# HGRN key panels first with level products between the later panels, mixer weights in 4 KB runs, and the first gates' exponential ahead of the last query pair

## Chip and metric

One core of a Trainium2 chip runs the whole kernel in one launch. The metric is device time of one execution in microseconds (us), the median of several. The engines are PE (TensorE), DVE (VectorE), ACT (ScalarE), POOL (GpSimd) and SP (SyncE); SP, ACT and POOL issue DMA transfers, which all run on the core's 16 DMA engines.

## What is computed

Four residual layers on 256 tokens of 1,024 features, float32. Each layer is a token mixer and then an expert retrieval (PEER). Layers 0 and 3 use HGRN, layer 1 dilated attention, layer 2 retention.

```python
for layer in range(DEPTH):                       # DEPTH = 4
    h = _rmsnorm(x, mix_norm[layer])
    x = x + mixer[layer % 3](h)                  # HGRN2, dilated attention, retention
    h = _rmsnorm(x, ffn_norm[layer])
    x = x + _peer_ffn(h, pk_w_q[layer], pk_keys[layer], pk_u[layer], pk_v[layer])

# HGRN2:  q, f, i, g = split(h @ w_in); forget = lb + (1 - lb) * sigmoid(f); k = (1 - lb) * sigmoid(-f)
#         gated linear recurrence of silu(q), k, i with log(forget); o = rmsnorm(o) * silu(g); o @ w_out
# PEER:   for each token and each of 8 heads the best 16 of 128*128 experts (top_k of sums of two key scores)
#         gate = softmax(top_s); act = gelu(h . u[idx]); out = sum over the 128 of gate * act * v[idx]
```

PEER gathers, for each token, 128 rows of `pk_u` and 128 of `pk_v`, 4 KB each.

## The kernel before

The 256 tokens are two tiles of 128 (partitions), so there are eight turns (layer and tile). The program lays the PEER gathers of turn T (called the background) beside the mixer and the queries of turn T+1 (the foreground); turn 0's foreground runs alone at the start, and turn 7's gathers run alone at the end.

A turn has 256 beats, one gather of 128 rows (512 KB) each, issued by POOL (L544) into a ring of 16 rows: 32 `u`, then `v` and `u` in turn, then the last 32 `v`. DVE takes the dot product of each `u` row with the hidden vector (L1137). Of the `v` rows, PE adds three in four into PSUM through a diagonal matrix that ACT makes (L565, L876), and DVE the fourth (L1143). A ring row is free for beat b+16 when its product of beat b is done.

Each engine runs one list in order. `at(beat)` lays the background instructions up to that beat before what follows, and `beats_of` says at which beat each foreground step stands. An instruction that waits for another engine therefore holds up the background products behind it on its engine, and through the ring POOL's gathers.

Weights come as panels of 2 MB through two slots (`wring`), issued by SP (L498) in the order of `panels_of`; the panel two places on is issued when PE has used up its slot. A panel is all 1,024 input rows by 512 columns, so a DRAM run is 2 KB. PE multiplies a panel by 32 matmuls (by feature, L626) or 8 (by token, L632) into one of two PSUM banks (`PP`); ACT empties it. Each shows twice that number of instructions in the trace, as do all these float32 matmuls.

HGRN has eight input panels: 0 and 1 are q, 2 and 3 the forget gate (from which keys and decay come), 4 and 5 values, 6 and 7 the output gate. From panels 2 and 3 DVE and ACT make the forget gate, its logarithm and its running sums; then seven levels follow, each with differences (DVE), an exponential (ACT), products (DVE), 8 matmuls (PE, L658) and a selection from PSUM (DVE, L1273). In the text, n counts levels from 0.

After the mixer come four query pairs (`queries`), each one weight panel, a transposition of keys and a score matmul. DVE picks the experts of pairs 0 and 1 in the foreground (`route_keys`, `route_pairs`, `route_rows`; about 5 us each), and those of pairs 2 and 3 in the next turn's background ("late", beats 34 to 64). `exponents` is ACT's exponential of the gates of a pair, `gates` DVE's division by their sum, at L1478, which waits for it.

Of the kernel before, what the change touches and what calls it, by code (L numbers as in the profile page):

```python
# [148 lines left out]

def panels_of(turn):  # L150

    kind = turn // TILES % 3
    first = [("in", j) for j in range((8, 9, 12)[kind])]
    out = [("out", 0), ("out", 1)] if kind != 2 else [("out", 0, 0), ("out", 0, 1), ("out", 1, 0), ("out", 1, 1)]
    return first + out + [("query", j) for j in range(PAIRS)]


def pp_uses(turn):
# [3 lines left out]
    if kind == 0:  # L162
        out += [("self", f) for f in range(2)]
        out += [("level", n, f) for n in range(len(LEVELS)) for f in range(2)]
# [65 lines left out]
def beats_of(turn):  # L230
# [3 lines left out]
    if kind == 0:  # L234
        for j in range(8):
            b["in", j] = 9 + 6 * j
        b |= {"sig": 33, "forget": 34, "ln": 38, "log": 40, "self": 57, "self_take": 59}
        for n in range(len(LEVELS) + 1):
            at = 60 + 8 * n
            b |= {("diff", n): at - 4, ("exp", n): at - 2, ("prod", n): at, ("pair", n): at + 2, ("pick", n): at + 5}  # L240
        b |= {"o": 124, "o_take": 126, "o_sum": 128, "o_root": 129, "y": 130, "y_turn": 133, "y_take": 135}
        b |= {("out", 0): 137, ("out", 1): 143, ("rest", 0): 142, ("rest", 1): 148}
        q, step, scale = 160, 8, 1.15
    elif kind == 1:
        for j in range(9):
            b["in", j] = 9 + 9 * j
        for h in range(HEADS):
# [6 lines left out]
    else:  # L254
# [6 lines left out]
        b |= {("out", 0, 0): 130, ("out", 0, 1): 136, ("rest", 0): 141}  # L261
        b |= {("out", 1, 0): 142, ("out", 1, 1): 148, ("rest", 1): 153}
# [35 lines left out]
def trunk(nc, A, out):  # L298
    ctx = ExitStack()
    with ctx:  # L300
# [83 lines left out]
        pair_ready = sem("pair_ready")  # L384
        att_ready = sem("att_ready")
# [79 lines left out]
        def _(sp):  # L465
# [3 lines left out]
            halves = [0]  # L469
            used = {}  # L470

            def source(name):
# [3 lines left out]
                if what == "in":  # L476
                    return w_i.rearrange("(k p) (n c) -> n p k c", p=P, c=PANEL)[rest[0]], KT
                if what == "query":
                    return A["pk_w_q"][turn // TILES].rearrange("(k p) (n c) -> n p k c", p=P, c=PANEL)[rest[0]], KT
                kt = 4 if turn // TILES % 3 == 1 else KT  # L480
                view = w_o.rearrange("(h k p) (n c) -> n h p k c", p=P, k=kt, c=PANEL)
                return view[rest[0], rest[1] if len(rest) > 1 else 0], kt

            for n, name in enumerate(W_ORDER):
                slot, _ = W_N[name]
                if n >= 2:
                    before = W_ORDER[n - 2]
                    if before[1] == "out" and len(before) > 3 and before[3] == 0:
                        sp.wait_ge(half_used, used[before])
                    else:  # L490
                        ps, use = PP_N[before[:3]]
                        sp.wait_ge(pp_full[ps], use + 1)
                if name[1] == "out" and len(name) > 3 and name[3] == 0:
                    halves[0] += 1
                    used[name] = halves[0]
                src, kt = source(name)
                dst = wring[:, slot, 0:kt * PANEL].rearrange("p (k c) -> p k c", k=kt)
                sp.dma_start(dst, src).then_inc(w_in[slot], 16)  # L498
# [51 lines left out]
        def _(pe):  # L550
# [54 lines left out]
            def weight(name, kt=KT):  # L605
# [3 lines left out]
                return wring[:, slot, 0:kt * PANEL].rearrange("p (k c) -> p k c", k=kt)  # L609
# [8 lines left out]
            def panel(name, beat, by_feature):  # L618

                at(beat)  # L620
                w = weight(name)
# [12 lines left out]

            def hgrn(T, B):
# [15 lines left out]
                for n in range(len(LEVELS)):  # L651
                    at(B["pair", n])
                    pe.wait_ge(pair_ready, due(pair_ready))
                    for f in range(2):
# [5 lines left out]
                        last.then_inc(full, 1)  # L660
                n = len(LEVELS)
# [927 lines left out]
```

## Time and profile before

| what | value |
|---|---|
| median of 3 runs | 3535.53 us (3532.17 to 3535.86) |
| the profiled execution's own time | 3529.78 us |
| its span, first to last instruction | 3527.9 us |
| busy share PE, DVE, ACT, POOL | 77%, 68%, 20%, 58% |
| bytes moved | 1353.23 MB, 384 GB/s over the span |

Times in the profile are microseconds from the span's start. PE's matmuls are pipelined, so a busy PE is not a PE at its peak. The DMA share is the mean busy share of the 16 engines; where packets of two transfers overlap on an engine it reads slightly above 1.

### The profile page before, as it was taken

The numbers are of one execution on the slowest core, as the hardware profiler recorded it, in microseconds if no ns is written. First come the engines' busy times: TensorE is split into PE (matmuls) and PEld (weight loads), VectorE is DVE, ScalarE is ACT, GpSimd is POOL, SyncE is SP. The second block draws the span as 40 slices with busy tenths as digits, with TensorE's granted clock in tenths as the row PEclk, the third lists the DMA queues.
The fourth block names the chain that finished last, engine by engine and source line by source line (L and its number), as shares of the span: only waits on it lengthen the run. The fifth ranks groups of instructions, "written<-read, shape, count | busy, mean of one in ns | idle before, by whom it ended". The sixth has DMA issues, their size and how long they took to land.

```text
span 3527.9 us, 29457 instructions
## 1 busy us (share of the span) xinstructions
PE 2715.2 (77%) x9449; PEld 1480.0 (42%) x9449; DVE 2408.9 (68%) x5053; ACT 703.6 (20%) x1436; POOL 2044.6 (58%) x2062
## 2 busy tenths in 40 slices
PE   7668788678877887787876888877878687883668
PEld 5564344334533345443354433544435443441223
DVE  3489856886569765784557835577966688668764
ACT  2122212222112221111111111122221122210111
POOL 0055755657565674755547546464764747647776
PEclk9789989898998999899998899998989899997889
DMA  7299999999999999999999999999999999989999
GB/s 272 84 366 402 409 400 372 404 404 409 398 394 402 406 403 402 392 401 403 405 397 360 401 402 406 398 363 401 407 402 392 384 401 409 401 317 401 397 409 369
DMA packets 431095, 1353.23 MB, mean 384 GB/s; under 512 B 35376, under 2 KB 35616, under 8 KB 430944
## 3 DMA queue, kind: packets, MB, share of 16 engines
q0 software_dynamic: 295280, 1074.26, 77.6%
q1 hardware_dynamic: 129712, 262.22, 19.7%
q10 hardware_dynamic: 5952, 14.88, 1.3%
q8 instruction: 78, 1.28, 0.1%
q14 instruction: 73, 0.60, 0.0%
HBM read 1350.17 MB, written 1.05 MB: 383 GB/s over the span
## 4 chain that ended last, share of the span: by engine, by line
DMA 39%; PE 26%; DVE 16%; POOL 12%; issue 6%; ACT 1%; DVEq 0%; SPq 0%; PEldq 0%; ACTq 0%; POOLq 0%
DMA ring<-in_pk_v,idx 24%; POOL ring L544 12%; PE VA L565 10%; PE PP L626 8%; DMA wring<-in_hg_w_in 7%; DVE ring L1137 5%; PE PP L632 4%; DMA ring<-in_pk_u,idx 4%; DMA wring<-in_rt_w_in 2%; PE PP L701 2%; DMA wring<-in_rt_w_out 1%; DMA wring<-in_pk_w_q 1%; PE PP L809 1%; DVE acc L1143 1%; DVE nidx L1408 1%
## 5 line engine op out<-in xcount | busy, mean ns | idle before, releaser
L565 PE MATMUL VA<-ring,diag 128*128 128x512 f32 x3072 | 1559.2, 650 | 483.4 <-DMA ring<-in_pk_v,idx 480.8
L1137 DVE CUSTOM_DVE_ANT_0 ring<-ring,HP 128x1024 f32<-128x1024 f32 x1024 | 1229.8, 1218 | 561.3 <-DMA ring<-in_pk_u,idx 547.0
L544 POOL DMA_INDIRECT ring<-in_pk_v,idx x1024 | 1026.9, 1003 | 886.2 <-PE VA L565 439.6
L544 POOL DMA_INDIRECT ring<-in_pk_u,idx x1024 | 1011.8, 988 | 581.2 <-issue 260.3
L565 PEld LDWEIGHTS VA<-ring,diag 128*128 128x128 f32 x3072 | 590.3, 204 | 1296.9 <-DMA ring<-in_pk_v,idx 668.3
L626 PE MATMUL PP<-hT,wring 128*128 128x128 f32 x3584 | 454.2, 291 | 102.0 <-DMA wring<-in_hg_w_in 55.7
L626 PEld LDWEIGHTS PP<-hT,wring 128*128 128x128 f32 x3584 | 449.3, 207 | 137.7 <-DMA wring<-in_hg_w_in 49.9
L876 ACT ACTIVATE diag<-ident,act_v 128x128 f32<-128x128 f32 x768 | 277.2, 394 | 933.1 <-PE VA L565 722.9
L1143 DVE SCALAR_TENSOR_TENSOR acc<-ring,act_v,acc 128x1024 f32<-128x1024 f32 x256 | 328.6, 1284 | 195.9 <-DMA ring<-in_pk_v,idx 188.7
L632 PE MATMUL PP<-wring,hT 128*128 128x512 f32 x800 | 374.2, 624 | 54.2 <-DMA wring<-in_hg_w_in 26.9
L632 PEld LDWEIGHTS PP<-wring,hT 128*128 128x128 f32 x800 | 159.4, 202 | 268.4 <-issue 194.7
L915 ACT ACTIVATE fg<-TP 128x512 f32<-128x512 f32 (+1 forms) x83 | 46.8, 564 | 447.1 <-PE TP L601 425.4
L1478 DVE TENSOR_REDUCE stat<-gate 128x2 f32<-128x32 f32 x32 | 5.8, 181 | 144.3 <-ACT gate L888 144.3
L601 PE MATMUL TP<-ident,hn 128*128 128x128 f32 x128 | 27.5, 386 | 98.5 <-DVE hn L1175 98.5
L658 PE MATMUL PP<-fg 128*128 128x128 f32 x448 | 67.8, 315 | 25.1 <-DVEq L1112 25.1
L1137 DVE DVE_READ_ACCUMULATOR2_ANT act_v<- 128x1 f32 x1024 | 84.0, 82 | 0.0
L658 PEld LDWEIGHTS PP<-fg 128*128 128x128 f32 x448 | 65.2, 227 | 40.7 <-DVEq L1112 32.3
L601 PE MATMUL TP<-ident,fg 128*128 128x128 f32 x320 | 53.2, 292 | 23.5 <-DVEq L1112 12.4
L809 PE MATMUL PP<-wring,fg 128*128 128x512 f32 x128 | 61.9, 640 | 11.7 <-DMA wring<-in_rt_w_out 11.7
L601 PEld LDWEIGHTS TP<-ident,hn 128*128 128x128 f32 x128 | 22.7, 202 | 110.1 <-DVE hn L1175 96.5
L868 ACT ACT_TABLE_LOAD x51 | 65.4, 1283 | 0.9
L601 PEld LDWEIGHTS TP<-ident,fg 128*128 128x128 f32 x320 | 41.4, 151 | 51.5 <-issue 20.3
(206 smaller groups left out, 1665.8 us busy)
## 6 DMA issues: line engine op xcount, KB each, us to landing
wring<-in_hg_w_in SPq DMA_DIRECT2D x32, 2048.0 KB, 19.7
wring<-in_pk_w_q SPq DMA_DIRECT2D x32, 2048.0 KB, 20.4
wring<-in_rt_w_in SPq DMA_DIRECT2D x24, 2048.0 KB, 20.4
wring<-in_at_w_in SPq DMA_DIRECT2D x18, 2048.0 KB, 20.4
wring<-in_hg_w_out SPq DMA_DIRECT2D x8, 2048.0 KB, 22.1
ring<-in_pk_u,idx POOLq DMA_INDIRECT x1024, 14.1
ring<-in_pk_v,idx POOLq DMA_INDIRECT x1024, 14.2
wring<-in_rt_w_out SPq DMA_DIRECT2D x8, 2048.0 KB, 20.3
```

The source lines that it names most:

```text
L544: pool.indirect_dma_start(ring[:, r, :], None, src, bass.IndirectOffsetOnAxis(ap=idx[:, turn % TILES, n:n + 1], axis=0), element_offset=tu ...
L565: last = pe.matmul(VA[:, c * PANEL:(c + 1) * PANEL], diag[:, (done - 1) % DIAGS, :], ring[:, beat % RING, c * PANEL:(c + 1) * PANEL], star ...
L601: last = pe.transpose(TP[0:b.shape[-1], slot, j * P:j * P + b.shape[0]], b, ident[0:b.shape[0], 0:b.shape[0]])
L626: last = pe.matmul(ps[:, o * P:(o + 1) * P], w[:, k, o * P:(o + 1) * P], hT[:, k, :], start=(k == 0), stop=(k == KT - 1))
L632: last = pe.matmul(ps, hT[:, k, :], w[:, k, :], start=(k == 0), stop=(k == KT - 1))
L658: last = pe.matmul(ps[:, j * P:(j + 1) * P], HE[n % 3][:, c:c + P], HE[n % 3][:, c:c + P], start=True, stop=True)
L701: last = pe.matmul(ps, HYT[:, k, :], w[:, k, :], start=(k == 0), stop=(k == KT - 1))
L809: last = pe.matmul(ps, RYT[:, half * KT + k, :], w[:, k, :], start=(half == 0 and k == 0), stop=(half == 1 and k == KT - 1))
L868: act.activation(act_v[:, t, mine_], act_v[:, t, mine_], ACT.Gelu).then_inc(gelu_ready, 1)
L876: act.activation(diag[:, (done - 1) % DIAGS, :], ident[:, :], ACT.Copy, scale=act_v[:, t, n:n + 1]).then_inc(diag_ready, 1)
L1137: dve.tensor_tensor_reduce(ring[:, r, :], ring[:, r, :], HP[:, :], 1.0, 0.0, ALU.mult, ALU.add, act_v[:, t, n:n + 1]).then_inc(u_used, 1)
L1143: dve.scalar_tensor_tensor(acc[:, :], ring[:, r, :], act_v[:, t, n:n + 1], acc[:, :], ALU.mult, ALU.add).then_inc(vd_used, 1)
```

## The change

Three edits.

First, the weight transfers. Input panels of all mixers come in pairs: a transfer brings 512 input rows by 1,024 columns (4 KB runs, still 2 MB), and two of them make two panels. PE adds the first half of the rows into both PSUM banks, then the second half (`wide`). The output weights are cut by rows alone (`wide_out`). HGRN's panels 4 to 7, attention's ninth panel and the query panels stay as they were. Of a tile's transfers, HGRN has 6 in 4 KB runs (4 in, 2 out) over four turns, attention 9 over two, retention 16 over two: 74 transfers of 2 MB (2,097,152 bytes). All bytes stay, and so do all matmuls; attention's output, two transfers of 1 MB, is now one of 2 MB.

Second, HGRN's order. The panels of the forget gate (2 and 3) come first, then 0 and 1. Panels 4 to 7 follow the matmuls of levels 1, 2, 4 and 5. The levels begin at beat 45 instead of 60 and are 9 beats apart instead of 8 (beats before the factor 1.15). ACT now copies the output gate from PSUM and takes its silu in one instruction after the levels; DVE waits for that (`g_ready`).

Third, the gates of pair 0: ACT takes their exponential ahead of the last query pair instead of after it. DVE's division for pair 0 moves behind `route_pairs` of pair 1, at 26 beats after the start of its route instead of 17; so does pair 1's to 26.

Attention's and retention's steps after a panel get new beats, since two panels now end together.

```diff
+HG_ORDER = (2, 3, 0, 1, 4, 5, 6, 7)
+HG_AFTER = {1: 4, 2: 5, 4: 6, 5: 7}
...
 def panels_of(turn):
 
     kind = turn // TILES % 3
-    first = [("in", j) for j in range((8, 9, 12)[kind])]
-    out = [("out", 0), ("out", 1)] if kind != 2 else [("out", 0, 0), ("out", 0, 1), ("out", 1, 0), ("out", 1, 1)]
+    first = [("in", g, half) for g in ((1, 0), range(4), range(6))[kind] for half in range(2)]
+    if kind == 0:
+        first += [("narrow", j) for j in range(4, 8)]
+    if kind == 1:
+        first += [("last",)]
+    out = [("out", half) for half in range((2, 1, 4)[kind])]
     return first + out + [("query", j) for j in range(PAIRS)]
...
     if kind == 0:
-        for j in range(8):
-            b["in", j] = 9 + 6 * j
-        b |= {"sig": 33, "forget": 34, "ln": 38, "log": 40, "self": 57, "self_take": 59}
+        for n, j in enumerate(HG_ORDER[:4]):
+            b["in", j] = 9 + 7 * n
+        b |= {"forget": 24, "ln": 28, "log": 30, "self": 41, "self_take": 43}
         for n in range(len(LEVELS) + 1):
-            at = 60 + 8 * n
+            at = 45 + 9 * n
+            if n in HG_AFTER:
+                b["in", HG_AFTER[n]] = at + 3
...
-        b |= {("gate", j): first + 14, ("gates", j): first + 17}
+        b |= {("gate", j): first + 14, ("gates", j): first + 26}
...
                 if what == "in":
-                    return w_i.rearrange("(k p) (n c) -> n p k c", p=P, c=PANEL)[rest[0]], KT
+                    wide = w_i[:, 0:4096] if turn // TILES % 3 == 1 else w_i
+                    return wide.rearrange("(h k p) (n c) -> n h p k c", p=P, k=4, c=D)[rest[0], rest[1]]
...
+            def wide(T, g, B, by_feature):
+
+                for half in range(2):
+                    at(B["in", 2 * g + half])
+                    w = weight((T, "in", g, half))
+                    for b in range(2):
+                        if half == 0:
+                            ps, full = take(T, "in", 2 * g + b)
+                        else:
+                            slot, _ = PP_N[T, "in", 2 * g + b]
+                            ps, full = PP[:, slot, :], pp_full[slot]
+                        for k in range(0 if by_feature else 4):
+                            last = pe.matmul(ps, hT[:, 4 * half + k, :], w[:, k, b * PANEL:(b + 1) * PANEL],
+                                             start=(half == 0 and k == 0), stop=(half == 1 and k == 3),
+                                             skip_group_check=True)
...
+                        if half:
+                            last.then_inc(full, 1)
+                    if half == 0:
+                        last.then_inc(half_used, 1)
...
             def hgrn(T, B):
                 t = T % TILES
                 HV = HV1 if t else HV0
-                for j in range(8):
-                    panel((T, "in", j), B["in", j], j < 4)
+                for g in (1, 0):
+                    wide(T, g, B, True)
...
+                    if n in HG_AFTER:
+                        panel((T, "in", HG_AFTER[n]), B["in", HG_AFTER[n]], False)
...
                 for j in range(PAIRS):
                     quads = slice(4 * j, 4 * j + 4)
+                    if j == PAIRS - 1:
+                        at(B["gate", 0])
+                        exponents(T, 0)
...
-                for j in range(2 if T else 1):
-                    at(B["gate", j])
-                    exponents(T, j)
+                if T:
+                    at(B["gate", 1])
+                    exponents(T, 1)
...
                     route_keys(T, j)
                     at(B["route", j, 1])
                     route_pairs(T, j)
+                    if j:
+                        at(B["gates", 0])
+                        gates(T, 0)
                     at(B["route", j, 2])
                     route_rows(T, j)
-                    at(B["gates", j])
-                    gates(T, j)
+                last = 1 if T else 0
+                at(B["gates", last])
+                gates(T, last)
```

PE in turn 0's foreground, which runs with no gathers beside it, before: four panels by feature (L626), four by token (L632), then the products of keys with queries (L649), all seven levels (L658) and the output steps.

```order
L626 MATMUL PP<-hT,wring 128x128 x128
L632 MATMUL PP<-wring,hT 128x512 x32
L649 MATMUL PP<-fg 128x128 x8
L658 MATMUL PP<-fg 128x128 x56
L683 MATMUL PP<-keep,fg 128x128 x8
L601 MATMUL TP<-ident,fg 128x128 x8
L701 MATMUL PP<-wring,fg 128x512 x16
```

PE at the same place now, where L684 is two wide pairs (panels 2 and 3, then 0 and 1), L730 the keys with queries, L739 the levels and L663 a panel by token.

```order
L684 MATMUL PP<-hT,wring 128x128 x128
L730 MATMUL PP<-fg 128x128 x8
L739 MATMUL PP<-fg 128x128 x16
L663 MATMUL PP<-wring,hT 128x512 x8
L739 MATMUL PP<-fg 128x128 x8
L663 MATMUL PP<-wring,hT 128x512 x8
L739 MATMUL PP<-fg 128x128 x16
L663 MATMUL PP<-wring,hT 128x512 x8
L739 MATMUL PP<-fg 128x128 x8
L663 MATMUL PP<-wring,hT 128x512 x8
L739 MATMUL PP<-fg 128x128 x8
L766 MATMUL PP<-keep,fg 128x128 x8
```

The first four panels' matmuls stand as before; each of the other four now stands behind a level's, and the levels follow on the first four.

DVE in turn 1's queries, before: the end of `route_rows` of pair 0 (L1459), three dot products (two rows each at L1137), the gates of pair 0 (L1478 to L1480) and the first step of `route_keys` of pair 1 (L1405).

```order
L1459 SCALAR_TENSOR_TENSOR idx<-small 128x32
L1137 ISA ring,act_v<-ring,HP 128x1024
L1137 ISA act_v 128x1
L1143 SCALAR_TENSOR_TENSOR acc<-ring,act_v,acc 128x1024
L1137 ISA ring,act_v<-ring,HP 128x1024
L1137 ISA act_v 128x1
L1137 ISA ring,act_v<-ring,HP 128x1024
L1137 ISA act_v 128x1
L1478 TENSOR_REDUCE stat<-gate 128x2
L1479 RECIPROCAL stat<-stat 128x2
L1480 TENSOR_TENSOR gate<-gate,stat 128x32
L1405 MAX val<-fg 128x8 x4
```

DVE now, a little later in the same turn: `route_pairs` of pair 1 (up to L1498), one dot product (L1203), then the gates of pair 0 (L1546 to L1548).

```order
L1493 TENSOR_TENSOR cand<-val 128x512
L1469 MAX small<-cand 128x8 x2
L1472 MAX_INDEX small<-small,cand 128x8 x2
L1476 MATCH_REPLACE cand<-small,cand 128x256 x2
L1469 MAX small<-cand 128x8 x2
L1472 MAX_INDEX small<-small,cand 128x8 x2
L1498 TENSOR_TENSOR gate<-small 128x32
L1203 ISA ring,act_v<-ring,HP 128x1024
L1203 ISA act_v 128x1
L1546 TENSOR_REDUCE stat<-gate 128x2
L1547 RECIPROCAL stat<-stat 128x2
L1548 TENSOR_TENSOR gate<-gate,stat 128x32
```

The gates of pair 0 moved behind two steps of pair 1's route and four dot products.

ACT in the same turn, before: scores of pair 2 (`later<-TP`), keys and query of pair 3 (L915, L1062), scores of pair 3, and then the exponentials of pairs 0 and 1 (L888); L876 makes diagonals for the background.

```order
L915 ACTIVATE later<-TP 128x512
L876 ACTIVATE diag<-ident,act_v 128x128
L915 ACTIVATE fg<-TP 128x512
L876 ACTIVATE diag<-ident,act_v 128x128
L1062 ACTIVATE fg<-PP 128x512
L876 ACTIVATE diag<-ident,act_v 128x128
L915 ACTIVATE later<-TP 128x512
L888 ACT_TABLE_LOAD
L888 ACTIVATE gate<-gate 128x32
L876 ACTIVATE diag<-ident,act_v 128x128 x2
L888 ACTIVATE gate<-gate 128x32
```

ACT now, with L970 and L1128 for those copies, L943 for the exponential and L931 for the diagonals.

```order
L970 ACTIVATE later<-TP 128x512
L943 ACT_TABLE_LOAD
L943 ACTIVATE gate<-gate 128x32
L931 ACTIVATE diag<-ident,act_v 128x128
L970 ACTIVATE fg<-TP 128x512
L931 ACTIVATE diag<-ident,act_v 128x128
L1128 ACTIVATE fg<-PP 128x512
L931 ACTIVATE diag<-ident,act_v 128x128
L970 ACTIVATE later<-TP 128x512
L931 ACTIVATE diag<-ident,act_v 128x128 x2
L943 ACTIVATE gate<-gate 128x32
```

The exponential of pair 0 moved from behind the last pair's copies to ahead of them; that of pair 1 stayed behind.

## Rows read from the trace of the kernel before

**Rows 1.** The page: span, two DMA queues with their share, the chain's engines, a gather's landing.

```profile
span 3527.9 us, 29457 instructions
...
q0 software_dynamic: 295280, 1074.26, 77.6%
q1 hardware_dynamic: 129712, 262.22, 19.7%
...
DMA 39%; PE 26%; DVE 16%; POOL 12%; issue 6%; ACT 1%; DVEq 0%; SPq 0%; PEldq 0%; ACTq 0%; POOLq 0%
...
ring<-in_pk_v,idx POOLq DMA_INDIRECT x1024, 14.2
```

**Rows 2.** Windows: us from:to, length, busy us (instructions) by engine, clock, DMA share, GB/s.

```profile
80.00:140.00 60.00, 34.17 (x160) 28.98 (x159) 36.29 (x51) 14.28 (x16) 0.00 (x0) 0.66 0.12 45
240.00:340.00 100.00, 80.40 (x289) 46.78 (x290) 97.04 (x237) 31.68 (x55) 55.61 (x55) 0.91 1.03 401
360.00:440.00 80.00, 63.04 (x223) 32.61 (x224) 66.42 (x103) 24.13 (x42) 61.01 (x61) 0.96 1.03 409
2403.00:2473.40 70.40, 56.53 (x177) 30.20 (x176) 59.48 (x168) 18.52 (x29) 28.15 (x29) 0.90 1.03 401
```

**Rows 3.** The same view at the ends of the seven overlapped turns.

```profile
560.00:620.00 60.00, 48.59 (x111) 20.75 (x112) 35.45 (x91) 12.10 (x27) 34.07 (x33) 0.91 0.96 359
1000.00:1040.00 40.00, 35.59 (x83) 15.41 (x81) 22.00 (x33) 6.38 (x15) 30.86 (x31) 1.00 0.99 381
1400.00:1440.00 40.00, 33.55 (x73) 14.71 (x74) 29.62 (x66) 8.27 (x18) 27.68 (x25) 0.91 0.98 374
1840.00:1900.00 60.00, 48.85 (x117) 20.60 (x116) 34.63 (x90) 12.89 (x26) 34.46 (x33) 0.97 0.91 336
2300.00:2360.00 60.00, 44.95 (x96) 17.96 (x96) 42.42 (x101) 10.21 (x23) 39.79 (x37) 0.96 0.94 344
2720.00:2760.00 40.00, 34.50 (x73) 14.37 (x74) 27.13 (x53) 7.95 (x18) 28.88 (x27) 0.92 0.92 332
3120.00:3200.00 80.00, 54.96 (x153) 25.19 (x151) 47.54 (x110) 11.01 (x26) 47.40 (x44) 0.90 0.82 300
```

**Rows 4.** Waits of the whole span: who for whom, us in total, times, longest.

```profile
POOL ring L544 <- DVE act_v L1137: 296.1, 210, 20.4
...
DVE stat L1478 <- ACT gate L888: 144.3, 8, 22.2
```

**Rows 5.** DVE's timeline at the end of the fifth gather turn.

```profile
2300.64 0.19 DVE L1478 TENSOR_REDUCE stat<-gate 128x2 f32<-128x32 f32 x1 [22.18 <-ACT gate L888]
```

**Rows 6.** POOL's timeline: the first gather, and the same turn's end.

```profile
187.70 1.02 POOL L544 DMA_INDIRECT ring<-in_pk_u,idx  x1 [180.75 <-DVE idx L1459]
...
2302.78 0.94 POOL L544 DMA_INDIRECT ring<-in_pk_v,idx  x1 [20.14 <-DVE act_v L1137]
```

**Rows 7.** PE's timeline of the start: panels (16 or 64 instructions each), then levels.

```profile
19.55 16.35 PE L626 MATMUL PP<-hT,wring 128*128 128x128 f32 x128 [7.14 <-DMA wring<-in_hg_w_in]
36.68 14.56 PE L626 MATMUL PP<-hT,wring 128*128 128x128 f32 x128 [0.78 <-DMA wring<-in_hg_w_in]
...
67.18 14.03 PE L632 MATMUL PP<-wring,hT 128*128 128x512 f32 x32 [0.83 <-DMA wring<-in_hg_w_in]
...
85.72 2.05 PE L658 MATMUL PP<-fg 128*128 128x128 f32 x16 [2.67 <-DVEq L1112]
...
112.74 3.78 PE L658 MATMUL PP<-fg 128*128 128x128 f32 x16 [2.31 <-DVEq L1112]
...
124.79 2.93 PE L683 MATMUL PP<-keep,fg 128*128 128x128 f32 x16 [2.24 <-DVEq L1112]
```

**Rows 8.** DVE's timeline of the start: the gate chain's first, level 0's first difference, a selection.

```profile
52.50 1.22 DVE L1211 TENSOR_TENSOR fg<-fg,lb 128x1024 f32<-128x1024 f32 x1 [28.88 <-ACT fg L942]
...
66.45 0.69 DVE L1241 TENSOR_TENSOR fg<-fg 128x512 f32<-128x512 f32 x1
...
87.20 1.60 DVE L1273 COPY_PREDICATED fg<-table,PP 128x512 f32<-128x512 int32 x2
```

More of the change, by code:

```diff
@@ L162, in pp_uses @@
     if kind == 0:
+        out = out[2:4] + out[0:2]
         out += [("self", f) for f in range(2)]
-        out += [("level", n, f) for n in range(len(LEVELS)) for f in range(2)]
+        for n in range(len(LEVELS)):
+            out += [("level", n, f) for f in range(2)]
+            if n in HG_AFTER:
+                out += [("in", HG_AFTER[n])]
         if t:
@@ L384, in trunk @@
         pair_ready = sem("pair_ready")
+        g_ready = sem("g_ready")
         att_ready = sem("att_ready")
@@ new lines, in wide_out @@
+            def wide_out(T, B, y, first):
+                halves = (2, 1, 4)[T // TILES % 3]
+                for half in range(halves):
+                    at(B["out", half])
+                    w = weight((T, "out", half))
+                    first(half)
+                    for b in range(2):
+                        if half == 0:
+                            ps, full = take(T, "out", b)
+                        else:
+                            slot, _ = PP_N[T, "out", b]
+                            ps, full = PP[:, slot, :], pp_full[slot]
+                        for k in range(4):
+                            last = pe.matmul(ps, y[:, 4 * half + k, :], w[:, k, b * PANEL:(b + 1) * PANEL],
+                                             start=(half == 0 and k == 0), stop=(half == halves - 1 and k == 3),
+                                             skip_group_check=True)
+                        if half == halves - 1:
+                            last.then_inc(full, 1)
+                    if half < halves - 1:
+                        last.then_inc(half_used, 1)
@@ L760, in attention @@
                 turn_to((T, "y", 0), [AO[:, j * P:(j + 1) * P] for j in range(4)])
[L761 to L769 removed]
+                wide_out(T, B, AYT, lambda half: taken_tp(T, "y", 0))
             def retention(T, B):
                 t = T % TILES
[L773 to L775 removed]
+                for g in range(6):
+                    wide(T, g, B, g < 2)
+                    if g == 3:
                         at(B["att"])
@@ L798, in retention @@
                     turn_to((T, "y", h), [RO[:, h, j * P:(j + 1) * P] for j in range(4)])
-                for c in range(2):
-                    for half in range(2):
-                        at(B["out", c, half])
-                        w = weight((T, "out", c, half))
-                        if c == 0:
-                            taken_tp(T, "y", 2 * half)
-                            taken_tp(T, "y", 2 * half + 1)
-                        if half == 0:
-                            ps, full = take(T, "out", c)
-                        for k in range(KT):
-                            last = pe.matmul(ps, RYT[:, half * KT + k, :], w[:, k, :], start=(half == 0 and k == 0),
-                                             stop=(half == 1 and k == KT - 1))
-                        last.then_inc(full if half else half_used, 1)
+                wide_out(T, B, RYT, lambda half: taken_tp(T, "y", half))
             def queries(T, B):
```

139 lines of the change are left out of this document (73 added, 66 removed).

## Prediction

> **What bounds the kernel now.** I first read the page. The span is 3527.9 us, and the longest part of the chain that ended last is DMA, 39% [rows 1]. The two large queues, POOL's gathers (q0) and SP's weights (q1), hold the 16 engines for 77.6% and 19.7% of the span, 97.3% together [rows 1]. So for most of the time the DMA engines are the bound, and a change pays where it takes load from them or fills time in which they have none.
>
> Then I read windows, to see where they are not full. Their columns after the length are PE, PEld, DVE, ACT and POOL. Full stretches show a DMA share of 1.03. With weights beside the gathers they move 401 GB/s, with gathers alone 409 [rows 2]. In the latter POOL is at its own limit too: 61 gathers in 80 us, 61.0 us busy, and 0.3 us between two of them. No row tells the two limits apart there; both give 409.
>
> Not full are the start and the ends of the turns. At the start no gather runs before 187.70 us, since POOL waits for DVE's first indices [rows 6]; from 80 to 140 us the DMA engines move only 45 GB/s [rows 2]. At the ends of the seven overlapped turns the windows fall to 300 to 381 GB/s [rows 3]. Against 402 they lose length times (1 - rate / 402): 6.4, 2.1, 2.8, 9.9, 8.7, 7.0 and 20.3 us, together 57.
>
> The waits name the cause of these dips. DVE waits eight times for ACT's exponential of the gates, 144.3 us in all [rows 4], one time in turn 0 and once in each later foreground. In the timeline such a wait lasts 22.18 us, to 2300.64 [rows 5]; POOL, which needs the dot products queued behind it on DVE, then issues its next gather at 2302.78 after 20.14 us [rows 6]. The ring runs empty and fills again over some 40 us. In the last of the seven no weights are left to load, so it loses most.
>
> **The start.** Only turn 0's foreground counts here, without gathers beside it. Before, PE ends its last panel at 67.18 + 14.03 = 81.21 and begins level 0 at 85.72, 4.5 us later [rows 7]. Now level 0 needs four panels. By two the forget gate's are in, at 19.55 + 16.35 = 35.9, and q's at 36.68 + 14.56 = 51.24 [rows 7]. The gate chain on DVE began 1.3 us behind its panels, at 52.50, and reached its first difference at 66.45 [rows 8]; from 37.2 it reaches that at 51.1, so it is not late. Level 0 can begin at 51.24 + 4.5 = 55.7, 30 us earlier.
>
> From level 0 to the output step took 124.79 - 85.72 = 39.1 us [rows 7]. Four panels now stand in between, 14.03 / 2 = 7.0 us each, 28 us. Cover: PE idled 2.31 us before a level for DVE's selection and products [rows 7], which the panel ahead of four levels now fills, 9 us. The levels took 3.78 us where the first took 2.05 [rows 7]; the granted clock of 80 to 140 us was 0.66 [rows 2], a mixture of its two levels. If the panels keep it up, four levels save 7 us more. So 28 - 9 - 7 = 12 us are added, and the first gather comes 30 - 12 = 18 us earlier. Bounds: if the levels stay slow, 11 us; if the panels too run at half the clock, 14 us each, a loss of 17 us; if all five slow levels speed up and their DVE work hides, a gain of 22. Panels and levels now follow each other with little idle time, as the panels did up to 81 us, so I take **-17 us**.
>
> **The transfers.** 74 transfers of 2.097 MB, 155 MB, go from 2 KB to 4 KB runs. Two readings give the price of a byte. By the page q1 takes 19.7 / 262.22 = 0.0751% of the span per MB and q0, whose rows are 4 KB, 77.6 / 1074.26 = 0.0722% [rows 1]. The difference over 155 MB is 0.45% of the span, 16 us. By the windows: POOL issued 55 gathers of 0.524 MB in 100 us at 401 GB/s and 29 in 70.4 us [rows 2], so weights were 28% and 46% of the bytes. If gathers move at 409, weights alone move at 382 or 392, and 155 MB at 409 instead save 27 or 16 us. I take **-20 us**, with 0 as the lower bound, for no mixer panel in 4 KB runs stands in the trace, and 27 as the upper. The cover to lose is none: these bytes lie where the share is 1.03.
>
> The Trainium skill speaks against this term: "DMA: Bandwidth & Descriptors", section "Specifications", puts line rate at runs of 512 bytes and more, so that 2 KB would be as good as 4 KB. By that page the term is 0 and the sum 20 us higher. The two rates of the windows and the two costs of the page of the profile disagree with it by 4 to 7%.
>
> **The turn ends.** The exponential of pair 0 now stands ahead of the last pair's copies on ACT, and DVE asks for it after two more steps of pair 1's route. It needs `route_pairs` of pair 0, long done. DVE therefore no longer stops there, and POOL's 20 us go with it. What is late next is the exponential of pair 1: it stands behind the last pair's scores on ACT as both did before, but DVE comes to it 27 beats after its old stop, over 30 us of gathers at 1.3 us, against waits of at most 22 [rows 4]. So the seven dips of 57 us go but for what DVE's own load leaves. In the last overlapped turn 16 beats at 409 GB/s last 20.5 us. An earlier stretch of 70.4 us with 29 gathers and two late routes kept DVE busy 59.5 us [rows 2], 2 us a beat, and the two routes here are such work. I leave 7 us and take **-50 us**. Bounds: 25, if another wait takes half, and 57. The first of the eight waits, in turn 0, gives nothing: POOL was filling the empty ring.
>
> **The three HGRN turns under gathers** (turns 1, 6 and 7). DVE is nearly full there already: 97.0 of 100 us and 59.5 of 70.4 [rows 2]. Two levels move in, each two differences and two products of 0.69 us and a selection of 1.60 [rows 8], 8.7 us, and level 0's first step, 3 us; the gate chain's 6 us move ahead of this stretch. So DVE has about 65 us of work. The loads of three panels, 6.3 MB or 15.7 us at 401, move out behind it, so DMA has 70.4 - 15.7 = 54.7. The 10 us between are covered by rows that land ahead: a gather lands after 14.2 us [rows 1], 11 at 1.3 us are under way, and the ring has 16, so 5 or 6.4 us at least. That leaves 3.6 us a turn, 11 in all; with no cover it is 30, with all rows as cover 0. I take **+10 us**. Attention and retention keep the beats of their loads; their steps wait for a pair and not a panel, within the ring's cover, and I cost them at 0. The larger silu on ACT is hidden by PE's output step.
>
> **Sum.** -17 - 20 - 50 + 10 = -77 us against the profiled execution's 3529.8, so 3452.8. The median of the runs is 5.7 us above that execution, which gives **3458 us**.
>
> **Rivals.**
> The wait moves instead of going: DVE still stops at the ends of turns, at pair 1's gates or for PE, and half the dips stay. For: DVE did wait at every turn. Against: the 27 beats. +25 us, 3483.
> The 4 KB runs bring nothing, because the engines are limited by bytes and not by packets: then 401 would come from something else that runs beside the weights. 3478. "DMA: Bandwidth & Descriptors" of the Trainium skill would have it so.
> All goes to its upper bound: -22 - 27 - 57 + 0 = -106, 3430.
> Slower: the panels between levels block PE. In turns 1, 6 and 7 twelve panels now stand where only gathers ran, 360 to 440 us and its likes. There PE was already busy 63 of 80 us [rows 2]. While a panel (7.0 us) and the next level (2 to 3.8) run, no `v` product is done, and POOL needs them. If nothing hides them they cost 12 x 10 = 120 us in place of the 10, 3568. It decides against the change once a panel costs more than 87 / 12 = 7.2 us, so only if a whole panel is exposed. Against it: the 5 rows of cover, 6.4 us.
>
> **How the numbers follow.** My forecast has 0.53 (own range 3440 to 3478), the moved wait 0.20, no gain of 4 KB 0.10, all upper bounds 0.09, the blocking panels 0.08. The range of 3425 to 3500 holds the first four and leaves out the last and the ends of the others. About 0.2%, 7 us, can be told from no change. Faster 0.90; the far end of the second and the near end of the last give 0.03 for the same; slower 0.07.
>
> **What would show it.** Right: the first gather near 171 us; DVE's wait for ACT at the gates close to 0 and the windows at turn ends near 400 GB/s; stretches with mixer weights at 405 or more. Wrong: PE's panels between the levels at 14 us at the start; a new wait of DVE or POOL above 10 us at beats 215 to 245; windows below 390 GB/s in the first 130 beats of turns 1, 6 and 7. The forecast fails most if DVE, which has the least room of all engines there, cannot take up the levels.

## The result, and the profile after

The changed kernel takes **3499.8 us** (median of 4 runs, 3497.3 to 3504.3), the kernel before 3534.1 (4 runs): ratio 0.9907, 95% interval 0.9895 to 0.9919. It is faster, but by 34 us where 77 were forecast, so at the upper edge of the range of 3425 to 3500. The profiled execution has a span of 3496.1 us. Line numbers have moved: dot products from L1137 to L1203, gathers from L544 to L575, PE's products with `v` from L565 to L596, levels from L658 to L739, panels between them on L663, selections from L1273 to L1339, gates from L1478 to L1546.

The page answers to [rows 1]:

```profile
span 3496.1 us, 29417 instructions
...
q0 software_dynamic: 295280, 1074.26, 77.8%
q1 hardware_dynamic: 91792, 262.22, 19.4%
...
ring<-in_pk_v,idx POOLq DMA_INDIRECT x1024, 17.5
```

The same bytes go out in 37,920 packets less on q1, and the two queues still hold the engines for 97.2% of the span. A gather of `v` rows now lands after 17.5 us.

**The start.** POOL's first gather and DVE's gates of turn 0 (to [rows 6]), then on PE the second pair of panels, level 0, a panel, a level, a panel and the last step before the output (to [rows 7]):

```profile
169.34 1.02 POOL L575 DMA_INDIRECT ring<-in_pk_u,idx  x1 [162.38 <-DVE idx L1523]
```

```profile
174.75 0.18 DVE L1546 TENSOR_REDUCE stat<-gate 128x2 f32<-128x32 f32 x1 [5.68 <-ACT gate L943]
```

```profile
34.84 14.73 PE L684 MATMUL PP<-hT,wring 128*128 128x128 f32 x128 [0.26 <-DMA wring<-in_hg_w_in]
...
54.84 2.95 PE L739 MATMUL PP<-fg 128*128 128x128 f32 x16 [2.36 <-DVEq L1178]
...
63.68 8.20 PE L663 MATMUL PP<-wring,hT 128*128 128x512 f32 x16
...
80.69 2.01 PE L739 MATMUL PP<-fg 128*128 128x128 f32 x16
...
97.66 7.11 PE L663 MATMUL PP<-wring,hT 128*128 128x512 f32 x16
...
108.86 2.05 PE L766 MATMUL PP<-keep,fg 128*128 128x128 f32 x16 [2.25 <-DVEq L1178]
```

Level 0 begins at 54.84, 30.9 us earlier; panels between levels last 7.1 to 8.3 us and the levels behind them 2.0 where the slow ones took 3.78. That last step comes 15.9 us earlier, the first gather 18.4.

**The turn ends.** Three of the seven windows of [rows 3], moved to where these ends now lie, and the two waits of [rows 4]:

```profile
553.00:613.00 60.00, 51.97 (x147) 25.20 (x146) 29.71 (x58) 11.98 (x25) 39.10 (x39) 0.91 1.03 409
2258.00:2318.00 60.00, 52.67 (x150) 25.40 (x151) 30.68 (x68) 12.36 (x24) 39.79 (x39) 0.97 1.03 410
3075.00:3155.00 80.00, 77.53 (x296) 43.56 (x295) 53.70 (x134) 17.17 (x39) 51.90 (x53) 0.98 1.03 407
```

```profile
POOL ring L575 <- DVE act_v L1203: 288.5, 240, 7.9
...
DVE stat L1546 <- ACT gate L943: 5.7, 1, 5.7
```

The windows that fell to 359, 344 and 300 GB/s are full. DVE's wait of 144.3 us is down to 5.7, all of it in turn 0, and POOL waits for a dot product 7.9 us at most, not 20.4.

**The HGRN turns under gathers.** Here the time went. Two kernels over the same 96 beats (31 to 127) of the sixth gather turn (turn 5's gathers, beside the HGRN of turn 6), in windows of beats 31 to 47, 47 to 63, 63 to 79 and 79 to 127; columns as in [rows 2]. The kernel before:

```profile
2403.00:2450.50 47.50, 36.69 (x136) 21.82 (x135) 37.06 (x95) 11.48 (x18) 18.27 (x18) 0.89 1.03 401
2450.50:2473.40 22.90, 19.85 (x43) 8.38 (x42) 22.42 (x74) 7.04 (x11) 9.87 (x11) 0.93 1.03 401
2473.40:2500.10 26.70, 22.81 (x80) 12.32 (x79) 24.93 (x46) 7.88 (x14) 19.25 (x19) 0.96 1.03 401
2500.10:2562.10 62.00, 49.54 (x164) 25.74 (x162) 55.41 (x86) 15.93 (x27) 47.67 (x48) 0.91 1.03 409
```

The changed kernel:

```profile
2373.90:2406.60 32.70, 25.05 (x109) 15.65 (x108) 31.79 (x94) 5.79 (x12) 17.87 (x18) 0.90 1.03 403
2406.60:2437.40 30.80, 13.04 (x40) 7.41 (x40) 29.04 (x83) 5.65 (x11) 15.93 (x15) 0.79 0.75 261
2437.40:2468.40 31.00, 24.57 (x69) 12.85 (x68) 23.75 (x44) 5.99 (x10) 11.39 (x13) 0.82 0.63 223
2468.40:2541.00 72.60, 63.86 (x184) 31.07 (x182) 52.72 (x81) 17.89 (x30) 50.10 (x50) 0.93 1.03 408
```

In the second window DVE is busy 29.0 of 30.8 us, with the late route of pair 3 and the first two levels, and DMA runs at 261 GB/s: POOL issues 15 gathers there, and SP no load between 2385.0 and 2457.5. In the third DMA is emptier still, 223 GB/s. Over that window as a whole no engine is full, DVE being idle 7 us and PE 6. But DVE is busy 21.0 of the 22 us up to 2459.4 and idle only then, so the engines wait for one another in turn. The timelines of DVE, PE and POOL show how:

```profile
2443.45 0.19 DVE L1523 SCALAR_TENSOR_TENSOR idx<-small 128x32 uint32<-128x32 f32 x1
...
2447.92 1.61 DVE L1339 COPY_PREDICATED fg<-table,PP 128x512 f32<-128x512 int32 x2
...
2465.29 0.74 DVE L1339 COPY_PREDICATED fg<-table,PP 128x512 f32<-128x512 int32 x1 [5.84 <-PE PP L739]
```

```profile
2436.02 3.78 PE L739 MATMUL PP<-fg 128*128 128x128 f32 x16 [13.34 <-DVEq L1178]
...
2448.86 8.63 PE L663 MATMUL PP<-wring,hT 128*128 128x512 f32 x16 [6.34 <-DVEq L1340]
2457.33 7.03 PE L596 MATMUL VA<-ring,diag 128*128 128x512 f32 x16
2464.20 1.95 PE L739 MATMUL PP<-fg 128*128 128x128 f32 x16
```

```profile
2459.48 0.93 POOL L575 DMA_INDIRECT ring<-in_pk_v,idx  x1 [13.49 <-PE VA L596]
```

Read them as one chain. DVE ends the rows of pair 3's late route at 2443.6 and so comes to its selection only at 2447.92. The selection frees the PSUM buffer for which PE's next panel has waited 6.34 us; in the program the panel stands at its level's beat + 3 and the selection at + 5, so PE asks first. The panel lasts 8.63 us, and through the wait and the panel the products with `v` stand behind it in PE's queue. POOL cannot reuse their ring rows and issues nothing for 13.49 us. The next level stands behind those products in turn, and now DVE waits for it, 5.84 us. (L1178 and L1340, with a q behind the engine, are empty instructions by which DVE signals.) The clock adds to it: PE had waited 13.34 us before the level at 2436.02, which took 3.78 us, with a granted clock of 0.50 from 2430 to 2440, the lower of its two levels (1.2 GHz); the level at 2464.20 took 1.95, with 1.00 from 2460 to 2470. What the clock costs by itself no run shows. POOL stops in the same way once in each of the other two turns:

```profile
326.06 0.94 POOL L575 DMA_INDIRECT ring<-in_pk_v,idx  x1 [13.58 <-PE VA L596]
...
2882.50 0.94 POOL L575 DMA_INDIRECT ring<-in_pk_v,idx  x1 [13.72 <-PE VA L596]
```

Over the whole span, of the changed kernel:

```profile
DVE fg L1339 <- PE PP L739: 61.1, 27, 6.1
PE PP L739 <- DVEq L1178: 59.3, 9, 13.3
...
PE PP L663 <- DVEq L1340: 28.8, 6, 6.3
```

and of the kernel before, where DVE's wait for a level was never over 1.0 us:

```profile
PE PP L658 <- DVEq L1112: 25.1, 10, 4.0
...
DVE fg L1273 <- PE PP L658: 8.4, 11, 1.0
```

SP's queue shows the same from the side of the loads (start, time and count of a group of issues). Before, four HGRN loads leave in the 47 us from 2404.89; after, four take 108.69 us, since a later panel's load waits until PE has used the panel two before it:

```profile
2404.89 46.97 SPq L498 DMA_DIRECT2D wring<-in_hg_w_in  x4
```

```profile
2365.05 108.69 SPq L529 DMA_DIRECT2D wring<-in_hg_w_in  x4
```

### The profile page after: what moved, and what is told of

The parts are those of the page before. It is cut to its first block, busy times and chain, and to the rows that moved or that the text cites. A ratio compares the mean times of both kernels' runs of the same rounds, so it can differ in the third digit from the quotient of the medians.

```text
span 3496.1 us, 29417 instructions
## 1 busy us (share of the span) xinstructions
PE 2700.8 (77%) x9449; PEld 1474.6 (42%) x9449; DVE 2410.8 (69%) x5053; ACT 694.5 (20%) x1427; POOL 2039.2 (58%) x2062
## 4 chain that ended last, share of the span: by engine, by line
DMA 40%; PE 25%; DVE 19%; POOL 10%; issue 6%; ACT 0%; DVEq 0%; SPq 0%; POOLq 0%; PEldq 0%
DMA ring<-in_pk_v,idx 26%; PE VA L596 13%; DMA ring<-in_pk_u,idx 12%; POOL ring L575 10%; DVE ring L1203 7%; PE PP L663 4%; PE PP L657 3%; PE PP L708 2%; DVE acc L1209 1%; DMA wring<-in_pk_w_q 1%; PE PP L678 1%; DVE nidx L1472 1%; DVE small L1472 1%; PE PP L739 1%; DVE small L1469 1%
## 5 line engine op out<-in xcount | busy, mean ns | idle before, releaser
L596 PE MATMUL VA<-ring,diag 128*128 128x512 f32 x3072 | 1562.2, 652 | 522.8 <-DMA ring<-in_pk_v,idx 489.3
L1203 DVE CUSTOM_DVE_ANT_0 ring<-ring,HP 128x1024 f32<-128x1024 f32 x1024 | 1230.7, 1219 | 629.4 <-DMA ring<-in_pk_u,idx 616.2
L575 POOL DMA_INDIRECT ring<-in_pk_v,idx x1024 | 1028.4, 1004 | 809.9 <-PE VA L596 459.1
L575 POOL DMA_INDIRECT ring<-in_pk_u,idx x1024 | 1004.8, 981 | 630.8 <-issue 254.3
L596 PEld LDWEIGHTS VA<-ring,diag 128*128 128x128 f32 x3072 | 595.8, 205 | 1330.9 <-issue 675.7
L931 ACT ACTIVATE diag<-ident,act_v 128x128 f32<-128x128 f32 x768 | 282.7, 395 | 982.4 <-PE VA L596 801.8
L657 PEld LDWEIGHTS PP<-hT,wring 128*128 128x128 f32 x2048 | 239.9, 194 | 36.0 <-issue 21.1
L657 PE MATMUL PP<-hT,wring 128*128 128x128 f32 x2048 | 241.8, 278 | 8.3 <-DMA wring<-in_pk_w_q 5.2
L684 PE MATMUL PP<-hT,wring 128*128 128x128 f32 x1536 | 202.4, 299 | 47.6 <-DMA wring<-in_hg_w_in 26.0
L684 PEld LDWEIGHTS PP<-hT,wring 128*128 128x128 f32 x1536 | 200.6, 216 | 58.3 <-DMA wring<-in_hg_w_in 22.1
L663 PE MATMUL PP<-wring,hT 128*128 128x512 f32 x288 | 141.4, 648 | 29.1 <-DVEq L1340 28.8
L970 ACT ACTIVATE fg<-TP 128x512 f32<-128x512 f32 (+1 forms) x83 | 46.9, 565 | 494.0 <-PE TP L632 472.3
L708 PE MATMUL PP<-wring,fg 128*128 128x512 f32 x288 | 127.5, 596 | 1.5 <-issue 1.5
L739 PE MATMUL PP<-fg 128*128 128x128 f32 x448 | 67.7, 315 | 59.3 <-DVEq L1178 59.3
L663 PEld LDWEIGHTS PP<-wring,hT 128*128 128x128 f32 x288 | 59.4, 210 | 107.9 <-issue 107.9
L739 PEld LDWEIGHTS PP<-fg 128*128 128x128 f32 x448 | 65.0, 225 | 74.1 <-DVEq L1178 65.9
L632 PE MATMUL TP<-ident,hn 128*128 128x128 f32 x128 | 26.1, 371 | 80.9 <-DVE hn L1241 80.9
L1339 DVE COPY_PREDICATED fg<-table,PP 128x512 f32<-128x512 int32 x56 | 41.0, 732 | 64.9 <-PE PP L739 61.1
L708 PEld LDWEIGHTS PP<-wring,fg 128*128 128x128 f32 x288 | 54.8, 191 | 70.2 <-issue 70.2
## 6 DMA issues: line engine op xcount, KB each, us to landing
wring<-in_hg_w_out SPq DMA_DIRECT2D x8, 2048.0 KB, 14.5
ring<-in_pk_v,idx POOLq DMA_INDIRECT x1024, 17.5
wring<-in_rt_w_out SPq DMA_DIRECT2D x8, 2048.0 KB, 14.5
```

The source lines that it names most:

```text
L575: pool.indirect_dma_start(ring[:, r, :], None, src, bass.IndirectOffsetOnAxis(ap=idx[:, turn % TILES, n:n + 1], axis=0), element_offset=tu ...
L596: last = pe.matmul(VA[:, c * PANEL:(c + 1) * PANEL], diag[:, (done - 1) % DIAGS, :], ring[:, beat % RING, c * PANEL:(c + 1) * PANEL], star ...
L657: last = pe.matmul(ps[:, o * P:(o + 1) * P], w[:, k, o * P:(o + 1) * P], hT[:, k, :], start=(k == 0), stop=(k == KT - 1))
L663: last = pe.matmul(ps, hT[:, k, :], w[:, k, :], start=(k == 0), stop=(k == KT - 1))
L684: last = pe.matmul(ps[:, o * P:(o + 1) * P], w[:, k, c:c + P], hT[:, 4 * half + k, :], start=(half == 0 and k == 0 and o == 0), stop=(half ...
L708: last = pe.matmul(ps, y[:, 4 * half + k, :], w[:, k, b * PANEL:(b + 1) * PANEL], start=(half == 0 and k == 0), stop=(half == halves - 1 a ...
```

## The experiments

All times are medians of 4 runs; the kernel before ran again beside them, 3530.2 us with e1 to e4, 3532.8 with e5 to e8 and 3535.4 with e9 and e10, and the ratio is to those; "lost" is DMA time lost in beats 47 to 95 of the three HGRN turns under gathers, worked out from windows of 16 beats as length times (1 - rate / 409) (for the changed kernel 18.0 + 25.5 + 17.0; the kernel before loses 2.8). As the kernel before differs by up to 5 us between these groups, so small a difference between runs of two groups tells nothing.

| kernel | us | ratio to before, interval | lost, us |
|---|---|---|---|
| changed kernel | 3499.8 | 0.9907, 0.9895 to 0.9919 | 60.5 |
| e1, old order in turns 1, 6, 7 | 3450.6 | 0.9771, 0.9751 to 0.9791 | 0.3 |
| e2, panel 4 beats later | 3480.1 | 0.9858, 0.9837 to 0.9878 | 37.6 |
| e3, late route of pair 3 later | 3456.5 | 0.9786, 0.9766 to 0.9807 | 12.1 |
| e4, gates as before | 3557.7 | 1.0073, 1.0052 to 1.0094 | not worked out |
| e5, old order everywhere | 3468.9 | 0.9817, 0.9801 to 0.9833 | not worked out |
| e6, 2 KB runs | 3513.2 | 0.9944, 0.9927 to 0.9961 | not worked out |
| e7, e2 and e3 together | 3455.2 | 0.9784, 0.9768 to 0.9800 | 9.5 |
| e8, before with the gates alone | 3495.3 | 0.9897, 0.9880 to 0.9913 | not worked out |
| e9, levels later | 3468.4 | 0.9810, 0.9794 to 0.9826 | 32.0 |
| e10, levels and panels later | 3456.6 | 0.9779, 0.9763 to 0.9795 | 14.5 |

**e1: new order in turn 0 only.** (`panels_of`, `pp_uses`, and the loops of PE and ACT choose by `early` likewise; panels 4 to 7 go in 4 KB runs too.)

```
+        early = turn == 0
+        if not early:
+            for j in range(8):
+                b["in", j] = 9 + 6 * j
+            b |= {"forget": 34, "ln": 38, "log": 40, "self": 57, "self_take": 59}
         for n in range(len(LEVELS) + 1):
-            at = 45 + 9 * n
+            at = 45 + 9 * n if early else 60 + 8 * n
...
```

> Only turn 0 keeps the new HGRN order; turns 1, 6 and 7 have the eight panels ahead of the levels again, at the old beats, all eight in 4 KB runs. Theory (the 66 us that are missing from the forecast are lost in the three HGRN turns under gathers): about 20 us come back in each of the three, so 3499.8 - 60 = 3440 us (3430 to 3455), with no window under 300 GB/s in beats 47 to 79 of those turns, and the first gather as early as in the changed kernel. Rival (the loss is elsewhere: the turn ends or the transfers gave less than forecast): within 10 us of the changed kernel, 3490 to 3505.

Measured 3450.6, 49.2 us faster than the changed kernel, a little less than the theory's 60. The same 96 beats:

```profile
2353.90:2398.30 44.40, 38.92 (x116) 19.17 (x116) 37.01 (x95) 11.49 (x20) 16.69 (x16) 0.92 1.03 409
2398.30:2421.40 23.10, 18.05 (x39) 7.40 (x38) 22.57 (x74) 1.92 (x5) 14.42 (x14) 0.93 1.03 410
2421.40:2449.70 28.30, 21.94 (x76) 12.44 (x75) 25.08 (x45) 7.87 (x13) 18.70 (x18) 0.88 1.03 409
2449.70:2510.00 60.30, 44.93 (x159) 22.73 (x157) 55.28 (x87) 15.56 (x27) 46.27 (x47) 0.97 1.02 402
```

DVE is as full as before in beats 47 to 63, and DMA is full as well: the loads of the eight panels lie beside the late routes again. So the new order costs about 49 us in the three turns. The four later panels in 4 KB runs are part of it, by e6 about 25 MB x 13.4 us / 155 MB = 2 us.

**e2: the panel later on PE.**

```
-                b["in", HG_AFTER[n]] = at + 3
+                b["in", HG_AFTER[n]] = at + 7
```

> One number: the panel behind a level is issued at the level's beat + 7 in place of + 3, behind DVE's selection (+ 5), so that PE does the v products of four more beats before it asks for the PSUM buffer. DVE's work and its beats stay. Theory A (the panel stands in PE's queue waiting for a buffer that DVE's late selection frees, and holds back the v products that POOL waits for): the 6.3 us wait of the panel and POOL's 13.5 us wait for v products shrink by half or more, 3499.8 - 35 = 3465 us (3450 to 3480). Rival B (DVE simply has more work than the gathers of those beats leave time for): no change, 3490 to 3507. Rival C (the length of a panel on PE holds back the products wherever it stands): no change either, and POOL still waits over 8 us for products behind a panel.

Measured 3480.1, 19.7 us faster, while A said 35 and B and C nothing; it is the slow end of A's range. DVE's work is unchanged, so this part of the loss was not work of DVE but the panel's place in PE's queue. POOL's longest wait for products falls from 13.7 to 7.4 us. What is left, 37.6 us lost, this run does not explain.

**e3: pair 3's late route out of the way.**

```
-LATE_AT = ((34, 40, 46), (52, 58, 64))
+LATE_AT = ((34, 40, 46), (106, 112, 118))
```

> Pair 3's late route goes from beats 52, 58, 64 to beats 106, 112, 118 of every turn, where DVE has room; some 16 us of DVE work leave the stretch of the levels, nothing else moves. Theories A and B (late selections or DVE's load): the dips at beats 47 to 79 of the three HGRN turns mostly go, 3499.8 - 45 = 3455 us (3440 to 3470). Rival C (a panel on PE is the cause, whatever DVE does): at most 10 us, 3488 to 3500.

Measured 3456.5, 43.3 us faster, with all panels still between the levels at + 3. Rival C, the mere length of a panel on PE, falls. A and B forecast the same here, so this run does not tell DVE's load from its late selections. The edit moves this route in all eight gather turns, but by the profiled executions 37 of the 40 us come back in the three beside HGRN. Beats 31 to 79 of the same turn, to the first three windows above; the lost 25 us are 8:

```profile
2362.20:2394.90 32.70, 24.01 (x108) 14.81 (x107) 31.79 (x94) 5.77 (x12) 17.89 (x18) 0.93 1.03 403
2394.90:2415.10 20.20, 14.37 (x47) 8.28 (x46) 18.78 (x32) 5.77 (x10) 13.98 (x14) 0.83 0.96 353
2415.10:2440.60 25.50, 22.04 (x64) 10.72 (x63) 18.46 (x31) 5.99 (x10) 13.60 (x15) 0.93 0.89 334
```

**e4: the third edit undone.** The gates' part of the diff reversed, on ACT and on DVE.

```
-        b |= {("gate", j): first + 14, ("gates", j): first + 26}
+        b |= {("gate", j): first + 14, ("gates", j): first + 17}
```

> The changed kernel with the third edit undone: both exponentials behind the last pair's scores on ACT, and the gates 17 beats behind the route on DVE. Theory (turn ends were worth the forecast 50 us): 3499.8 + 45 = 3545 us (3535 to 3557), DVE waits again some 20 us for ACT at each turn end, and windows there fall to 300 to 380 GB/s. Rival (the wait moved: only half was gained): +10 to +28, 3510 to 3528.

Measured 3557.7, 57.9 us slower and just past the theory's range; DVE's wait is back, 152.4 us in eight:

```profile
DVE stat L1539 <- ACT gate L943: 152.4, 8, 25.5
```

Part of it lies in turn 0, where the forecast saw nothing to gain: there the first dot product runs at 188.79 against 176.84, after a wait of 15.61 us for ACT (15.60 in the kernel before).

**e5: the old order in all four HGRN turns.** e1 with `early = turn < 0`.

> All four HGRN turns have the old order and beats; the 4 KB runs (for all eight panels) and the new place of the gates stay. Theory (the new order is worth the forecast 17 us at the start and costs about 49 us in the three turns under gathers, as turns 1, 6 and 7 alone gave back): 3450.6 + 17 = 3468 us (3460 to 3476), with the first gather near 187 us again. Rival (the new order gives nothing at the start that lasts, since DVE's first dot products wait for other work): 3447 to 3457.

Measured 3468.9, 18.3 us behind e1, the theory's number (15.7 when each is set against the kernel before of its own group); the first gather is back at 188.85, against 171.45 in e1. The start's gain lasts.

**e6: 2 KB runs.** (PE's waits for a chunk count both transfers.)

```
-                sp.dma_start(dst, source(name)).then_inc(w_in[slot], 16)
+                if kt == KT:
+                    sp.dma_start(dst, source(name)).then_inc(w_in[slot], 16)
+                else:
+                    for b in range(2):
+                        cols = slice(b * PANEL, (b + 1) * PANEL)
+                        sp.dma_start(dst[:, :, cols], source(name)[:, :, cols]).then_inc(w_in[slot], 16)
...
```

> The changed kernel, with each chunk of mixer weights loaded by two transfers of 1 MB whose runs are 2 KB, in place of one of 2 MB with 4 KB runs: same bytes, same ring slots, same order and beats. Theory (a byte in 2 KB runs takes the DMA engines 4 to 7% longer): 3499.8 + 18 = 3518 us (3512 to 3528), with stretches of weights beside gathers at 400 to 402 GB/s. Rival (the length of the runs does not matter at 2 KB): 3495 to 3505.

Measured 3513.2, 13.4 us slower; the rival falls. It is not the doubled number of transfers either: the kernel before, with one transfer for each panel, also moved 401 [rows 2]. The same 60 us of the span, with weights beside gathers in both, in e6 and then in the changed kernel:

```profile
640.00:700.00 60.00, 40.68 (x92) 17.20 (x91) 55.68 (x144) 18.93 (x40) 31.84 (x33) 0.89 1.03 402
```

```profile
640.00:700.00 60.00, 41.26 (x88) 17.62 (x87) 52.65 (x138) 17.49 (x37) 29.03 (x30) 0.83 1.03 409
```

**e7: e2 and e3 together.** Both diffs.

> Both mendings of the changed kernel together: pair 3's late route at beats 106 to 118, and the panel behind a level at the level's beat + 7. Theory (the two are links of one chain: the late route delays the selection, the selection holds the panel, the panel holds the v products): mending one leaves little for the other, 3456.5 - 8 = 3448 us (3442 to 3456). Rival (two losses that add): 3456.5 - 20 = 3437 us (3430 to 3441).

Measured 3455.2, 1.3 us from e3 and 25 from e2: the two are links of one chain, not two losses that add.

**e8: the third edit alone, on the kernel before.** The gates' part of the diff.

> The kernel before with the third edit alone: pair 0's exponential ahead of the last pair's scores, its gates inside pair 1's route, pair 1's gates 26 beats behind. Theory (the wait at seven turn ends, forecast at 50, and some 10 us at the first dot product of turn 0, as undoing the edit cost 58): 3534 - 58 = 3476 us (3468 to 3486). Rival (the forecast's: turn 0 gives nothing): 3534 - 48 = 3486 us or above.

Measured 3495.3, so 37.5 us against the 3532.8 of before in the same runs. The theory falls; the time lies in the rival's range, 9 us above its number. The rival's reason does not hold, though: from POOL's first gather to DVE's 32nd dot product turn 0 takes 65.7 us, and 71.2 in the kernel before. Alone the edit is worth 37.5, in the changed kernel 57.9.

**e9: the levels later, nothing else.**

```
-            at = 45 + 9 * n
+            at = 60 + 8 * n
-        b |= {"o": 118, "o_take": 120, "o_sum": 122, "o_root": 123, "y": 124, "y_turn": 127, "y_take": 129}
-        b |= {("out", 0): 132, ("out", 1): 138, ("rest", 0): 140, ("rest", 1): 143}
+        b |= {"o": 124, "o_take": 126, "o_sum": 128, "o_root": 129, "y": 130, "y_turn": 133, "y_take": 135}
+        b |= {("out", 0): 137, ("out", 1): 143, ("rest", 0): 145, ("rest", 1): 148}
```

> The changed kernel with the levels and the output step of the HGRN turns at the beats of the kernel before (the first level 17 beats later, so behind the last step of pair 3's late route), the panels still between the levels and all instructions the same. Turn 0, which has no beats, is untouched. Theory (the loss is the collision of the earlier levels with the late route on DVE, and the waits that it sends on to PE and POOL): most of the 49 us come back, 3499.8 - 42 = 3458 us (3448 to 3466). Rival (panels between levels, with loads that come later, cost by themselves wherever they stand): at most 15 us come back, 3485 to 3500.

Measured 3468.4: 31.4 us come back, 11 fewer than the theory said and twice the rival's most, so neither range holds.

**e10: e9 with the panel at + 6.**

> The same with the panel behind a level at the level's beat + 6 in place of + 3. Theory (with selections on time the panel no longer waits, so its place does not matter, as with the late route moved): within 6 us of the run before it. Rival (the panel's own 7 us on PE still cost POOL some time in each of twelve places): 10 us or more faster than it, and the fastest of all.

Measured 3456.6, 11.7 us faster than e9. The theory falls and the rival's number held, though the kernel is not shown to be the fastest of all. The rival's reason is not what the traces show: a panel still lasts 7.03 us on PE, but it now stands behind the selection that frees its buffer. The first panel between levels of the sixth gather turn waits 3.39 us in e9 and not at all in e10, where three products (12 instructions) run ahead of it, and POOL's longest wait for products falls from 11.6 to 7.1 us:

```profile
2452.61 10.10 PE L663 MATMUL PP<-wring,hT 128*128 128x512 f32 x16 [3.39 <-DVEq L1340]
```

```profile
2441.53 6.62 PE L596 MATMUL VA<-ring,diag 128*128 128x512 f32 x12
2447.98 7.03 PE L663 MATMUL PP<-wring,hT 128*128 128x512 f32 x16
```

Across the seven kernels whose lost time was worked out, time follows it: 22.9, 28.5, 46.0, 48.4, 51.0 and 60.2 us less lost (e2, e9, e10, e3, e7, e1) made the kernel 19.7, 31.4, 43.1, 43.3, 44.6 and 49.2 us faster. e1, which keeps the change where it pays and leaves it out where it does not, has the lowest time, 3450.6 us, 2.3% below the kernel before; by the ratios e1, e3, e7 and e10 cannot be told apart.

## Why the prediction was wrong

**The start, -17.** Right: 16 to 18 by e5 and e1. The levels behind panels took the 2.0 us of the sum, the panels 7.1 to 8.3 in place of 7.0, so the output step came 15.9 us earlier and not 18; the first gather at 169.34 is luck by some 2 us, as e1, e2, e3, e7, e9 and e10 with the same start have it at 169.7 to 171.7.

**The transfers, -20.** Right in kind, too large in size: 13.4 by e6, between its bounds of 0 and 27. The rival without a gain falls with the 402 and 409 GB/s of e6's two windows. "DMA: Bandwidth & Descriptors" of the Trainium skill, section "Specifications", gives 512 bytes as the smallest transfer for line rate. If a run is meant, e6 would by that rule have taken the changed kernel's time, and these windows disagree with it.

**The turn ends, -50.** Right that DVE's wait goes and does not move: no window there is below 407 GB/s. The size lies between 37.5 (alone) and 57.9 (undone). The remark that the wait of turn 0 gives nothing does not hold: from the first gather to the 32nd dot product the edit saves about 6 us both alone (65.7 against 71.2) and in the changed kernel (71.2 against 77.4). As it saves as much in both, the 20 us between the two sizes come from elsewhere; why they depend on the other edits was not tried.

**The three HGRN turns, +10.** This is the step that failed: about +49, an error of 39 us against a whole miss of 43. It set DVE's work against the transfers of beats 31 to 63, let the ring cover most of the 10 us between, and looked no further. DVE's work was well estimated (60.8 us busy in those 63.5, forecast 65). In beats 47 to 63 turns 1 and 7 lose 3.5 and 2.5 us (at 362 and 376 GB/s), about the 3.6 forecast. Turn 6 loses 11.1, as if there were no cover. That makes 17 of the 60 us lost, 6 more than the forecast 11, so the cover explains little of the error.

The other 43 lie in beats 63 to 79, which the sum put at nothing. POOL stops there for 13.5 to 13.7 us in each turn, by the order of the queues: route, selection, panel, products, gather. A busy time per engine and window does not show that. e2 takes 20 us of the price away without touching DVE's work, so that much is the panel's place on PE. The rest goes when the late route moves away from the levels (e3, e7) or the levels from the route (e9, with e10), so it comes of the two meeting on DVE. How much of it is DVE's load itself, and how much the waits that it hands on, no run separates.

The prediction had named the sign: windows below 390 GB/s in the first 130 beats of turns 1, 6 and 7.

**The rivals.** "The panels between levels block PE", given 0.08, was the nearest in mechanism: PE did hold back products, POOL did wait 13.5 us. Its price was too high: 49 us in twelve places is 4.1 us each, not 10, so the change stayed faster. Its condition, whether a whole panel is exposed, was not the deciding one: e3 leaves every panel where it is and is faster by 43 us, with PE's wait for selections down from 28.8 to 16.6 us. The moved wait and the upper bounds did not come true.

**What the sum leaves open.** The parts taken singly, -18.3 - 13.4 - 37.5 + 49.2, make -20; the change made -34.3. The 14 us between are within the 20 us by which the third edit is worth more beside the others. The sum did not have that gain, so it is luck that the time still came to the edge of the range.

## What to carry to other kernels

Where engines with queues in order hand work to each other, busy times only bound a change from below: draw the chain (who frees what, and what stands behind the one that waits) for each place into which a step is moved. Before work moves earlier under a DMA bound, look at what else the engine that releases its buffers does in those beats, and at which loads move out of them: DVE-bound beats were free only while weights filled the DMA engines. An order that pays where nothing runs beside it (18 us at the start) can cost more where it overlaps (49 us in three turns), and may be used in the one place alone. Where a step asks for a buffer, place it behind the step that frees it (20 us by e2, 12 by e10).

## What the runs showed of the hardware

With weights in 4 KB runs beside gathers of 4 KB rows the DMA engines moved 409 GB/s, as with gathers alone; in 2 KB runs 402 (e6). The DMA share reads 1.03 in both, so a full share does not show that packets could be cheaper.
